# Rotating the state-space inputs in SBUF instead of in place in PSUM, with an earlier release of the PSUM bank

## The chip, the cores and the metric

One core of one Trainium2 chip runs the whole kernel. The metric is the device time of one execution in microseconds (us), the median of several runs.

## The reference, cut to what matters

The kernel computes a trunk of two pre-norm layers on 256 tokens of width 1024, all in float32. Each layer has a mixer (differential attention beside a bidirectional diagonal state-space model, gated, summed and projected) and a feed-forward part: a dense SwiGLU in layer 0, a top-2-of-8 expert SwiGLU in layer 1. The change lies in the state-space model of the mixers:

```python
for direction in range(2):
    a_bar = jnp.exp(lam * dt)                       # complex, one per state
    bu = jnp.einsum('gph,bsgh->bsgp', b_bar, uc)    # input to each complex state
    _, states = lax.associative_scan(_linear_recurrence_combine, (a_seq, bu),
                                     reverse=(direction == 1), axis=1)
    y = y + jnp.real(jnp.einsum('ghp,bsgp->bsgh', c_mat, states))
```

So every state follows x[t] = a_bar x[t-1] + bu[t] with complex a_bar. There are 32 groups of 64 states and two directions.

## The kernel before

**The recurrence.** VectorE's scan instruction is real. The kernel therefore turns each input by the phase that a_bar would have given it, scans real and imaginary parts with a real radius, and turns the result forward again. One scan step `q` (16 a layer, `PAIRS`) handles two groups: 128 states on the partitions. In the free direction lie the real and imaginary part (`r`), the direction (`d`) and 128 positions, so 512 columns in all.

**The work for one q** passes through three engines:

- TensorE, `s5_in` (L515): eight matmul passes write the inputs of the states into the PSUM bank `PV[q % 2]`. There are two such banks, so `s5_in(q)` waits on `zs_ready` for the scans of q - 2 (L518).
- GpSimd, `phase_products` (L1752): four products of 256 columns (the helper at L328, recorded as L330) for the phase table. VectorE, `phases` (L1259): a subtraction (L1264) and an addition (L1265), all in SBUF, make the table `wtab[q % 2]` of them.
- VectorE, `s5_scan` (L1267): a product into `rot2` in SBUF (L1274), a product in place in PSUM (L1275), an addition and a subtraction in place in PSUM (L1276, L1277), each behind a wait for the one before (`own.step`), then four scans of 128 columns out of PSUM into `zs` (L1284), which signal `zs_ready`.
- GpSimd, `turn_forward` (L1763): four products (L1775), then a subtraction and an addition (L1781, L1782), which make the states `xst[q % 2]`. L1775 waits for `zs_ready`; its end signals `zs_used`, for which VectorE's next scans wait. L1781 waits for `y_done`, TensorE's end with the states of q - 2.
- TensorE, `s5_out` (L527): ten matmuls with the states into `PY`.

**The order around it** is written out by hand. In the mixer's loop over s (8 turns a layer, L1363 on VectorE) VectorE does: the low part of a weight tile (`split_static`, L1199: all in SBUF, 2048 columns), the row maximum of a tile of attention scores (L1290), `s5_scan(2s)`, `phases(2s+1)`, the softmax factors (L1295, L1297), `s5_scan(2s+1)`, the attention weights (L1304, two SBUF tensors), `phases(2s+2)`. GpSimd does for each q `phase_products(q+1)` and then `turn_forward(q)`. TensorE does in turn s: `s5_in(2s)`, half of the scores, `s5_in(2s+1)`, the other half, the transposes of the attention weights of s - 1 (L564, behind L1304), a weight tile's projection, the head product of s - 1 (behind the evacuation L929 on ScalarE), `s5_out(2s-2)`, `s5_out(2s-1)`. ScalarE takes the exponentials (L916) after the row maximum, the evacuations of gates (L911), then L929. All matmuls but the transposes are recorded as L458.

Of the kernel before, what the change touches and what calls it, by code (L numbers as in the profile page):

```python
# [18 lines left out]
P = 128  # L19
# [81 lines left out]
def build(nc, x, norm_mix, w_in, attn_lambda, attn_subln, ssm_lam_re, ssm_lam_im, ssm_log_dt, ssm_b_re, ssm_b_im,  # L101
# [4 lines left out]
    MUL, ADD, SUB = ALU.mult, ALU.add, ALU.subtract  # L106
    ctx = ExitStack()
    with ctx:
# [3 lines left out]
        def sem(name):  # L112
            return ctx.enter_context(nc.semaphore(name))
# [31 lines left out]
        def area(start, size):  # L145
            return ssm[:, start:start + size]
# [5 lines left out]
        w16t = area(10496, 512).rearrange("p (r j c) -> p r j c", r=2, c=8)  # L152
        TMP = 11008
        wtab = [area(TMP + 512 * i, 512).rearrange("p (r c) -> p r c", r=2) for i in range(2)]
        rot2 = area(TMP + 1792, 512).rearrange("p (r c) -> p r c", r=2)
        zs = area(TMP + 2304, 512).rearrange("p (r c) -> p r c", r=2)
        po1 = area(TMP + 2816, 512).rearrange("p (r c) -> p r c", r=2)
# [33 lines left out]
        v_ready = sem("v_ready")  # L191
        mats_ready, blocks_ready, bbt_ready, cbm_ready = sem("mats_ready"), sem("blocks_ready"), sem("bbt_ready"), sem("cbm_ready")
        ct_ready, bzero_ready, small_tabs = sem("ct_ready"), sem("bzero_ready"), sem("small_tabs")
        pv_full, wtab_ready, php_ready = sem("pv_full"), sem("wtab_ready"), sem("php_ready")
        zs_ready, zs_used, states_ready, y_done = sem("zs_ready"), sem("zs_used"), sem("states_ready"), sem("y_done")
        max_ready, exp_ready, w_ready, wt_tr, wt_ready = sem("max_ready"), sem("exp_ready"), sem("w_ready"), sem("wt_tr"), sem("wt_ready")
        o_ready, avar_ready, aroot_ready, a_ready = sem("o_ready"), sem("avar_ready"), sem("aroot_ready"), sem("a_ready")
# [130 lines left out]
        def phase_product(tt, dst, l, q, r1, r16):  # L328

            return tt(dst.rearrange("p (d a c) -> p d a c", d=2, a=8),  # L330
                      w1t[:, r1, q::PAIRS, :].unsqueeze(2).broadcast_to([P, 2, 8, 16]),
                      w16t[:, r16, q::PAIRS, :].unsqueeze(3).broadcast_to([P, 2, 8, 16]), MUL)
# [123 lines left out]
        def _(pe):  # L456
            def mm(o, a, b, start, stop):
                return pe.matmul(o, a, b, start=start, stop=stop)  # L458
# [56 lines left out]
            def s5_in(l, q):  # L515

                if 16 * l + q >= 2:
                    pe.wait_ge(zs_ready, 16 * l + q - 1)  # L518
                b, r0 = q // 2, (q % 2) * 64
                v = PV[q % 2][:, :].rearrange("p (r d c) -> p r d c", r=2, d=2)  # L520
                for d in range(2):
                    for r in range(2):
                        rhs = ut2[r0:r0 + 64, b, :] if d == 0 else ut2[r0:r0 + 64, b, ::-1]
                        m = mm(v[:, r, d, :], bbt[r0:r0 + 64, d, r, b, :], rhs, True, True)
                m.then_inc(pv_full, 1)
# [48 lines left out]
            def mixer(l):  # L574
# [50 lines left out]
                for s in range(8):  # L625
                    s5_in(l, 2 * s)
                    scores(l, s, 0)
                    s5_in(l, 2 * s + 1)
                    scores(l, s, 1)
                    if s > 0:  # L630
                        weights_t(l, s - 1)
                    proj(t + 8 + s, l, 4 + s // 2, 4 * (s % 2), s % 2 == 0, s % 2 == 1)
                    if s == 0:
                        wait_read(pe, (l, "cb", 0))
                        pe.wait_ge(pj_free[1], pj_read(l, 3))
                    if s > 0:
                        head_out(l, s - 1)
                        s5_out(l, 2 * s - 2)
                        s5_out(l, 2 * s - 1)
# [553 lines left out]
        def _(dve):  # L1193
            own = Order(dve, dve_own)
            tt, ts, stt = dve.tensor_tensor, dve.tensor_scalar, dve.scalar_tensor_tensor
# [71 lines left out]
            def s5_scan(l, q):  # L1267

                n = 16 * l + q
                v = PV[q % 2][:, :].rearrange("p (r c) -> p r c", r=2)  # L1270
                w = wtab[q % 2]
                dve.wait_ge(pv_full, n + 1)
                dve.wait_ge(wtab_ready, n + 1)
                own.step(tt(rot2, v[:, ::-1, :], w[:, 1:2, :].broadcast_to([P, 2, 256]), MUL))  # L1274
                own.step(tt(v, v, w[:, 0:1, :].broadcast_to([P, 2, 256]), MUL))  # L1275
                own.step(tt(v[:, 0, :], v[:, 0, :], rot2[:, 0, :], ADD))  # L1276
                own.step(tt(v[:, 1, :], v[:, 1, :], rot2[:, 1, :], SUB))  # L1277
                if n > 0:
                    dve.wait_ge(zs_used, n)
                for r in range(2):  # L1280
                    for d in range(2):
                        half = slice(d * P, (d + 1) * P)
                        j = 32 * l + d * PAIRS + q
                        m = dve.tensor_tensor_scan(zs[:, r, half], par[:, RAD2, j:j + 1].broadcast_to([P, P]),  # L1284
                                                   v[:, r, half], 0.0, MUL, ADD)
                m.then_inc(zs_ready, 1)

            def row_max(l, j):
# [43 lines left out]
            def mixer(l):  # L1332
# [30 lines left out]
                for s in range(8):  # L1363
                    split_static(t + 10 + s)
                    row_max(l, s)
                    s5_scan(l, 2 * s)
                    phases(l, 2 * s + 1)
                    softmax_factors(l, s)
                    s5_scan(l, 2 * s + 1)
                    weights(l, s)  # L1370
                    if s < 7:
                        phases(l, 2 * s + 2)
# [291 lines left out]
        def _(pool):  # L1664
            own = Order(pool, pool_own)
            tt = pool.tensor_tensor
# [85 lines left out]
            def phase_products(l, q):  # L1752


                if 16 * l + q > 0:
                    pool.wait_ge(wtab_ready, 16 * l + q)
                if 16 * l + q >= 2:
                    pool.wait_ge(zs_used, 16 * l + q - 1)
                for dst, (r1, r16) in zip([wtab[q % 2][:, 0, :]] + php, ((0, 0), (1, 1), (0, 1), (1, 0))):
                    m = phase_product(tt, dst, l, q, r1, r16)  # L1760
                m.then_inc(php_ready, 1)
# [27 lines left out]
            for l in range(2):  # L1789
                if l == 1:  # L1790
                    pool.wait_ge(y_done, PAIRS)
                    load_matrices(1)
                    pool.wait_ge(at_lo_ready, at_count(0, "m", 3))
                    phasors(1)
                build(l)
                if l == 0:
                    pool.wait_ge(b_laid, 2)
                    phasors(0)
                pool.wait_ge(blocks_ready, l + 1)
                pool.wait_ge(mats_ready, 2 * l + 2)  # L1800
                for xs in xst:
                    pool.memset(xs[:, :, 0, 0:1], 0.0)
                    pool.memset(xs[:, :, 1, P:P + 1], 0.0)
                phase_products(l, 0)
                for q in range(PAIRS):
                    if q + 1 < PAIRS:
                        phase_products(l, q + 1)
                    turn_forward(l, q)
# [42 lines left out]
```

## Time and profile before

| | |
|---|---|
| median of 3 runs | 1603.72 us (1603.38 to 1605.17) |
| the profiled execution, its own time | 1603.38 us |
| its span, first to last instruction | 1601.5 us |
| busy, share of the span | TensorE 92%, VectorE 78%, ScalarE 56%, GpSimd 25% |
| mean granted TensorE clock | 0.97 |
| the scan loops | 111 to 245 us (layer 0), 577 to 697 us (layer 1) |

Busy shares are means over the whole span. GpSimd works almost only in the mixers, so its 25% says little of them. In the profile PE is TensorE's matmuls and PEld its weight loads, DVE is VectorE, ACT ScalarE, POOL GpSimd. A time in brackets behind a row is the engine's idle time before it and what ended it. Names such as `raw`, `bank`, `qk` are buffers with the numbers left out: `raw` holds `rot2`, `wtab`, `zs` and the states in SBUF, `php_last` is also in SBUF, `bank` is PSUM.

### The profile page before, as it was taken

How to read it: one execution, taken by the hardware profiler on the slowest of the kernel's cores; microseconds unless marked ns; L12 is line 12 of the kernel's file. 1: busy time of each engine (PE TensorE's matmuls, PEld its weight loads, DVE VectorE, ACT ScalarE, POOL GpSimd, SP SyncE). 2: the span in 40 equal slices, each digit the busy share in tenths (PEclk: the TensorE clock that was granted, in tenths of full speed). 3: DMA queues.
4: the chain of work that ended last, by engine and by line, in shares of the span. 5: the costliest groups of instructions: out<-in, count | busy, mean ns of one | idle time of the engine just before them, and what ended most of it. 6: DMA issues, size and time to landing. Idle time of an engine off the chain costs nothing.

```text
span 1601.5 us, 21844 instructions
## 1 busy us (share of the span) xinstructions
PE 1481.2 (92%) x7397; PEld 1199.2 (75%) x7397; DVE 1241.9 (78%) x1315; ACT 895.2 (56%) x970; POOL 395.3 (25%) x502
## 2 busy tenths in 40 slices
PE   2789898999998989989799999999999999999996
PEld 1666667888886766668688788887888878888784
DVE  5668895755445689867588988889888898888985
ACT  3543324544446533244376777767776677766774
POOL 4689993760000289930000000000000000000000
PEclk9898999999999999999799999999999999999998
DMA  7431215465554512149299999999999999999980
GB/s 207 133 131 53 70 63 151 152 210 183 186 195 137 164 54 79 54 140 322 80 366 366 328 363 329 356 362 319 363 328 355 362 319 364 329 355 338 343 292 27
DMA packets 269002, 373.48 MB, mean 233 GB/s; under 512 B 12944, under 2 KB 215952, under 8 KB 268816
## 3 DMA queue, kind: packets, MB, share of 16 engines
q1 hardware_dynamic: 265376, 366.47, 67.7%
q0 software_dynamic: 1280, 3.16, 1.0%
q10 hardware_dynamic: 2288, 3.11, 0.7%
q8 instruction: 32, 0.52, 0.1%
q14 instruction: 26, 0.21, 0.0%
HBM read 371.65 MB, written 1.05 MB: 233 GB/s over the span
## 4 chain that ended last, share of the span: by engine, by line
PE 71%; DVE 15%; ACT 5%; issue 4%; POOL 3%; DMA 1%; ACTq 0%; DVEq 0%; POOLq 0%
PE bank L458 68%; DVE lo L1199 4%; ACT hi L862 2%; DVE raw L1284 2%; PE bank L476 1%; DVE raw L1265 1%; PE bank L792 1%; DMA subln<-in_attn_subln_dram 1%; DVE raw L1264 1%; POOL raw L330 1%; DVE bank L1275 1%; DVE raw L1274 1%; DVE at_lo L1610 1%; DVE at_lo L1579 1%; POOL raw L1671 1%
## 5 line engine op out<-in xcount | busy, mean ns | idle before, releaser
L1199 DVE TENSOR_TENSOR lo<-raw,hi 128x2048 fp32r<-128x2048 f32 x347 | 806.6, 2329 | 175.4 <-ACT hi L862 165.9
L862 ACT ACTIVATE hi<-raw 128x2048 fp32r<-128x2048 f32 x347 | 662.7, 1914 | 91.3 <-PE bank L458 90.7
L458 PE MATMUL bank<-hi,at_hi 128*128 128x512 f32 x1280 | 519.8, 406 | 32.4 <-DVE lo L1199 8.9
L458 PE MATMUL bank<-hi,at_lo 128*128 128x512 f32 x1280 | 505.0, 395 | 0.0
L458 PE MATMUL bank<-lo,at_hi 128*128 128x512 f32 x1280 | 504.6, 394 | 0.0
L458 PEld LDWEIGHTS bank<-hi,at_hi 128*128 128x128 f32 x1280 | 244.3, 191 | 86.0 <-issue 25.9
L458 PEld LDWEIGHTS bank<-hi,at_lo 128*128 128x128 f32 x1280 | 243.5, 190 | 52.6
L458 PEld LDWEIGHTS bank<-lo,at_hi 128*128 128x128 f32 x1280 | 244.7, 191 | 46.5
L458 PE MATMUL bank<-hi,ht_hi 128*128 128x512 f32 x440 | 172.7, 392 | 4.4 <-DVE ht_lo L1511 3.5
L458 PE MATMUL bank<-hi,ht_lo 128*128 128x512 f32 x440 | 171.8, 390 | 0.0
L458 PE MATMUL bank<-lo,ht_hi 128*128 128x512 f32 x440 | 171.8, 390 | 0.0
L458 PE MATMUL bank<-raw 128*32 128x128 f32 (+2 forms) x896 | 127.2, 291 | 15.3 <-DVE raw L1284 14.6
L1107 ACT ACTIVATE ht_hi<-bank 128x256 fp32r<-128x256 f32 (+1 forms) x99 | 40.5, 409 | 162.4 <-PE bank L792 122.7
L1775 POOL TENSOR_TENSOR raw<-raw 128x256 f32<-128x256 f32 x128 | 128.5, 1033 | 9.0 <-issue 5.1
L458 PEld LDWEIGHTS bank<-raw 128*32 128x32 f32 (+2 forms) x896 | 93.4, 137 | 49.8 <-issue 34.2
L458 PEld LDWEIGHTS bank<-hi,ht_hi 128*128 128x128 f32 x440 | 82.7, 188 | 24.9 <-DVE ht_lo L1511 6.1
L458 PEld LDWEIGHTS bank<-hi,ht_lo 128*128 128x128 f32 x440 | 82.9, 188 | 17.4
L458 PEld LDWEIGHTS bank<-lo,ht_hi 128*128 128x128 f32 x440 | 82.9, 188 | 16.9
L916 ACT ACTIVATE qk<-bank,small 128x256 f32<-128x256 f32 x32 | 14.9, 470 | 133.5 <-DVE small L1291 133.5
L1511 DVE TENSOR_TENSOR ht_lo<-bank,ht_hi 128x256 fp32r<-128x256 f32 (+1 forms) x99 | 44.5, 449 | 41.6 <-ACT ht_hi L1107 41.6
L1670 POOL TENSOR_TENSOR raw<-raw,par 128x1024 f32<-128x1024 f32 x6 | 18.3, 3044 | 200.4 <-ACT raw L990 173.2
L330 POOL TENSOR_TENSOR raw<-raw 128x256 f32<-128x256 f32 x96 | 63.4, 688 | 11.2 <-DVE raw L1265 11.2
(222 smaller groups left out, 1194.6 us busy)
## 6 DMA issues: line engine op xcount, KB each, us to landing
raw<-in_moe_w_dram SPq DMA_DIRECT2D x528, 512.0 KB, 5.4
raw<-in_ffn_w_dram SPq DMA_DIRECT2D x66, 512.0 KB, 4.3
raw<-in_w_in_dram SPq DMA_DIRECT2D x64, 512.0 KB, 4.7
raw<-in_w_branch_dram SPq DMA_DIRECT2D x16, 512.0 KB, 4.0
raw<-in_w_out_dram SPq DMA_DIRECT2D x16, 512.0 KB, 4.6
raw<-in_w_glu_dram SPq DMA_DIRECT2D x4, 512.0 KB, 4.1
xres<-in_x_dram SPq DMA_DIRECT2D x1, 1024.0 KB, 5.1
areg<-in_norm_mix_dram ACTq DMA_DIRECT2D x2, 512.0 KB, 7.7
```

What stands on the lines that cost most here:

```text
L330: return tt(dst.rearrange("p (d a c) -> p d a c", d=2, a=8), w1t[:, r1, q::PAIRS, :].unsqueeze(2).broadcast_to([P, 2, 8, 16]), w16t[:, r16 ...
L458: return pe.matmul(o, a, b, start=start, stop=stop)
L476: last = pe.transpose(bank[:, i * rows:(i + 1) * rows], src, ident[0:rows, 0:rows])
L792: m = pe.transpose(TR[0][:, f * P:(f + 1) * P], v_flat[:, FC + f * P:FC + (f + 1) * P], ident)
L862: act.activation(hi[:, slot, :], src, ACT.Copy).then_inc(hi_ready, 1)
L1107: act.activation(ht_hi[:, :, 0:cols], TR[0][:, 0:2 * cols].rearrange("p (f s) -> p f s", f=2), ACT.Copy).then_inc(ht_hi_ready, 1)
L1199: tt(lo[:, slot, :], src, hi[:, slot, :].bitcast(f32), SUB).then_inc(lo_ready, 1)
L1264: tt(w[:, 0, :], w[:, 0, :], php[0], SUB)
L1284: m = dve.tensor_tensor_scan(zs[:, r, half], par[:, RAD2, j:j + 1].broadcast_to([P, P]), v[:, r, half], 0.0, MUL, ADD)
L1511: tt(ht_lo[:, :, 0:cols], TR[0][:, 0:2 * cols].rearrange("p (f s) -> p f s", f=2), ht_hi[:, :, 0:cols].bitcast(f32), SUB).then_inc(ht_lo_r ...
L1670: tt(t1, a, b_re, MUL)
L1775: m = tt(dst, z[:, :, half], w[:, r:r + 1, half].broadcast_to([P, 2, P]), MUL)
```

## The change

A new buffer `rot1` in SBUF, 512 columns, holds the first product, which was made in place in PSUM. The two products no longer wait for each other; the second one signals a new semaphore, `pv_free`. The addition and the subtraction now read `rot1` and `rot2` and write `rot1`, without a wait between them; the scans read `rot1`. `s5_in` on TensorE waits on `pv_free` where it waited on `zs_ready`. GpSimd gets one more wait, on `pv_free`, ahead of `phase_products`.

```diff
+        rot1 = area(TMP + 1280, 512).rearrange("p (r c) -> p r c", r=2)
...
             def s5_in(l, q):
                 if 16 * l + q >= 2:
-                    pe.wait_ge(zs_ready, 16 * l + q - 1)
+                    pe.wait_ge(pv_free, 16 * l + q - 1)
...
                 dve.wait_ge(pv_full, n + 1)
                 dve.wait_ge(wtab_ready, n + 1)
-                own.step(tt(rot2, v[:, ::-1, :], w[:, 1:2, :].broadcast_to([P, 2, 256]), MUL))
-                own.step(tt(v, v, w[:, 0:1, :].broadcast_to([P, 2, 256]), MUL))
-                own.step(tt(v[:, 0, :], v[:, 0, :], rot2[:, 0, :], ADD))
-                own.step(tt(v[:, 1, :], v[:, 1, :], rot2[:, 1, :], SUB))
+                tt(rot1, v, w[:, 0:1, :].broadcast_to([P, 2, 256]), MUL)
+                tt(rot2, v[:, ::-1, :], w[:, 1:2, :].broadcast_to([P, 2, 256]), MUL).then_inc(pv_free, 1)
+                dve.wait_ge(pv_free, n + 1)
+                tt(rot1[:, 0, :], rot1[:, 0, :], rot2[:, 0, :], ADD)
+                own.step(tt(rot1[:, 1, :], rot1[:, 1, :], rot2[:, 1, :], SUB))
                 if n > 0:
                     dve.wait_ge(zs_used, n)
...
                         m = dve.tensor_tensor_scan(zs[:, r, half], par[:, RAD2, j:j + 1].broadcast_to([P, P]),
-                                                   v[:, r, half], 0.0, MUL, ADD)
+                                                   rot1[:, r, half], 0.0, MUL, ADD)
...
                 if 16 * l + q >= 2:
+                    pool.wait_ge(pv_free, 16 * l + q - 1)
                     pool.wait_ge(zs_used, 16 * l + q - 1)
```

## Rows read from the trace of the kernel before

**Rows 1.** The page's chain that ended last, share of the span by engine.
```profile
PE 71%; DVE 15%; ACT 5%; issue 4%; POOL 3%; DMA 1%; ACTq 0%; DVEq 0%; POOLq 0%
```
**Rows 2.** Windows of both scan loops: length, each engine's busy us, clock, DMA.
```profile
111.00:245.00 134.00, 116.46 (x667) 86.43 (x666) 116.81 (x208) 37.10 (x87) 124.74 (x156) 0.91 0.19 64
577.00:697.50 120.50, 110.93 (x652) 82.58 (x652) 103.88 (x183) 33.57 (x81) 114.66 (x144) 0.94 0.15 53
```
**Rows 3.** Timeline of VectorE, one turn of the loop: start, us, line, operation.
```profile
604.73 0.42 DVE L1264 TENSOR_TENSOR raw<-raw 128x256 f32<-128x256 f32 x1
605.08 0.94 DVE L1265 TENSOR_TENSOR raw<-raw,php_last 128x256 f32<-128x256 f32 x1
...
606.54 0.68 DVE L1274 TENSOR_TENSOR raw<-bank,raw 128x512 f32<-128x512 f32 x1
...
607.99 0.43 DVE L1276 TENSOR_TENSOR bank<-bank,raw 128x256 f32<-128x256 f32 x1
...
608.92 1.35 DVE L1284 TENSOR_TENSOR_SCAN raw<-par,bank 128x128 f32<-128x128 f32 x4
610.19 0.72 DVE L1304 SCALAR_TENSOR_TENSOR qk<-qk,small 128x256 f32<-128x256 f32 x1
612.00 0.94 DVE L1264 TENSOR_TENSOR raw<-raw 128x256 f32<-128x256 f32 x1 [1.09 <-POOL php_last L330]
612.87 0.96 DVE L1265 TENSOR_TENSOR raw<-raw,php_last 128x256 f32<-128x256 f32 x1
613.75 2.82 DVE L1199 TENSOR_TENSOR lo<-raw,hi 128x2048 fp32r<-128x2048 f32 x1
...
618.74 0.43 DVE L1276 TENSOR_TENSOR bank<-bank,raw 128x256 f32<-128x256 f32 x1
...
619.68 1.35 DVE L1284 TENSOR_TENSOR_SCAN raw<-par,bank 128x128 f32<-128x128 f32 x4
```
**Rows 4.** Timeline of GpSimd in the same turn and just behind it.
```profile
604.86 3.12 POOL L1775 TENSOR_TENSOR raw<-raw 128x256 f32<-128x256 f32 x4 [0.16 <-issue]
...
608.75 0.72 POOL L1782 TENSOR_TENSOR raw<-raw 128x256 f32<-128x256 f32 x1
609.44 1.95 POOL L330 TENSOR_TENSOR raw<-raw 128x256 f32<-128x256 f32 x3
...
611.93 5.24 POOL L1775 TENSOR_TENSOR raw<-raw 128x256 f32<-128x256 f32 x4
...
612.63 0.92 POOL L1775 TENSOR_TENSOR raw<-raw 128x256 f32<-128x256 f32 x1
...
618.63 1.78 POOL L330 TENSOR_TENSOR raw<-raw 128x256 f32<-128x256 f32 x3
620.37 0.62 POOL L330 TENSOR_TENSOR php_last<-raw 128x256 f32<-128x256 f32 x1
621.16 3.11 POOL L1775 TENSOR_TENSOR raw<-raw 128x256 f32<-128x256 f32 x4 [0.18 <-issue]
624.95 0.73 POOL L1781 TENSOR_TENSOR raw<-raw 128x256 f32<-128x256 f32 x1 [0.67 <-PE bank L458]
```
**Rows 5.** Both engines at layer 0's end, where GpSimd had been idle.
```profile
240.10 0.46 DVE L1304 SCALAR_TENSOR_TENSOR qk<-qk,small 128x256 f32<-128x256 f32 x1
...
240.31 2.88 POOL L1775 TENSOR_TENSOR raw<-raw 128x256 f32<-128x256 f32 x4 [0.94 <-DVE raw L1284]
```
**Rows 6.** All instances of two lines: ns minimum/median/maximum, starts, shapes.
```profile
L1274 DVE TENSOR_TENSOR raw<-bank,raw x32: 677/678/694, 115.0 to 688.6; 128x512 f32<-128x512 f32 x32
...
L1284 DVE TENSOR_TENSOR_SCAN raw<-par,bank x128: 393/394/420, 117.4 to 691.9; 128x128 f32<-128x128 f32 x128
```
**Rows 7.** TensorE's head product in the timeline; windows behind it (clock third from last).
```profile
619.92 0.71 PE L458 MATMUL bank<-vreg,qk 128*128 128x128 f32 x4 [2.14 <-ACT qk L929]
...
622.00:624.00 2.00, 2.00 (x10) 1.33 (x10) 1.93 (x5) 1.06 (x2) 2.00 (x4) 0.50 0.00 0
```
**Rows 8.** GpSimd's waits, 105 to 700 us: total us, times, longest.
```profile
POOL raw L1781 <- PE bank L458: 4.9, 6, 1.3
```

More of the change, by code:

```diff
@@ L193, in build @@
         ct_ready, bzero_ready, small_tabs = sem("ct_ready"), sem("bzero_ready"), sem("small_tabs")
-        pv_full, wtab_ready, php_ready = sem("pv_full"), sem("wtab_ready"), sem("php_ready")
+        pv_full, pv_free, wtab_ready, php_ready = sem("pv_full"), sem("pv_free"), sem("wtab_ready"), sem("php_ready")
         zs_ready, zs_used, states_ready, y_done = sem("zs_ready"), sem("zs_used"), sem("states_ready"), sem("y_done")
```

## The prediction

> **What bounds the kernel now.** I read the page first. The chain that ended last is mostly TensorE with VectorE behind it [rows 1], but that is a mean over unlike stages, and the change touches only the state-space scans. So I took the windows of the two layers' scan stretches next [rows 2]. There GpSimd, a quarter of the span on the whole page, is busy 124.74 of 134.00 us in layer 0 and 114.66 of 120.50 us in layer 1, more than VectorE (116.81, 103.88), and the DMA share is only 0.15 to 0.19. This stretch is 16% of the span, and GpSimd and VectorE set its pace together. What I then want to see is the hand-over between them, so I read one turn of the loop over s (two scans, `q` even and `q` odd) on both engines, 604.86 to 621.16 us [rows 3, 4]: a period of 16.30 us.
>
> In that period GpSimd never stops. It turns an even scan forward (L1775 four times, L1781, L1782), makes the four phase products of the next even scan (L330), turns the odd scan forward, makes the next odd scan's products. VectorE meets it twice. At 612.00 VectorE, which has waited 1.09 us, gets the phase products and starts `phases` [rows 3]. At 621.16 GpSimd starts L1775, 0.13 us after the scans on VectorE end (619.68 + 1.35 = 621.03), while its own last product ended at 620.99 [rows 3, 4]. So there are two halves. Even half, 604.86 to 611.93 (7.07 us): GpSimd alone sets it, VectorE has 1.09 us to spare. Odd half, 611.93 to 621.16 (9.23 us): both are full and arrive within 0.04 us of each other.
>
> **What two SBUF inputs cost beside GpSimd.** The same instruction has two prices. L1264, all operands in SBUF, takes 0.42 us at 604.73, where it begins before GpSimd's L1775, and 0.94 us at 612.00 beside it; L1265 takes 0.94 and 0.96 [rows 3]. L1304, two SBUF tensors, takes 0.72 us beside L330 [rows 3] and 0.46 us at 240.10, where GpSimd sits idle until 240.31 [rows 5]. L1274, with one input in PSUM and one in SBUF, takes 677 to 694 ns in all 32 places whatever GpSimd does, and the scans, whose data comes from PSUM, 393 to 420 ns in all 128 [rows 6]. GpSimd pays too: the L1775 beside L1264 takes 0.92 us where L1781 takes 0.73, and three L330 take 1.95 us beside L1304 against 1.78 us without [rows 4]. The engines take turns. From 612.00 on: L1264 ends at 612.94; the L1775 beside it ends 0.61 later (612.63 + 0.92 = 613.55); L1265 ends 0.28 after that (613.83). So a round is 0.88 us beside a 0.73 us GpSimd operation, and 0.77 us beside L330, which is 0.11 shorter (0.62 against 0.73).
>
> The Trainium skill has the rule behind this (SBUF — State Buffer, Who interferes with whom): a DVE instruction with two SBUF inputs contends with a GpSimd instruction that reads SBUF, and one with at most one SBUF input does not. The trace agrees for L1264, L1304 and L1274.
>
> **The change part by part.**
>
> Two multiplications. Both forms keep one PSUM and one SBUF input, so each costs what L1274 costs, 0.68 us; the second one's 0.70 us in PSUM goes. The wait between them goes as well. They take 607.99 - 606.54 = 1.45 us now [rows 3]. L1265 starts 0.35 us after L1264 (605.08 - 604.73), which lasts 0.42, so without a wait operations overlap by 0.07 [rows 3]. New: 0.61 + 0.68 + 0.04 for the wait that stays = 1.33, a gain of 0.12 us a scan. The Trainium skill (VectorE: DVE Perf Modes, The DRAIN you can't avoid) has it that chained operations gain nothing by dropping the semaphore between them; the overlap of L1264 and L1265 speaks against that here, and by that rule the gain would be nothing.
>
> Two additions. Until now their inputs were a PSUM bank and `rot2` (0.43 us, row of 607.99). Now they are `rot1` and `rot2`, both SBUF: the form of L1264. Free of GpSimd 0.42 us, beside it the round of 0.88 or 0.77.
>
> Four scans. Their data was in PSUM; now it is `rot1`, and the radius `par`, spread over the row, is in SBUF too: two SBUF tensors. No scan in the trace has that. Bounds: nothing extra (0.32 us from scan to scan, (1.35 - 0.39)/3), or the full round. Below nothing I exclude: the waits and sizes are the same and L1264 against the PSUM addition differ by 0.01 us. I take the full round, since L1304, also another kind of instruction than tensor_tensor, behaves as L1264 does.
>
> The waits. `pv_free` on VectorE replaces one own wait. On GpSimd it stands ahead of the `zs_used` wait of the same value, which is signalled only after the scan that follows that `pv_free`: it costs nothing. On TensorE `s5_in` may start at the end of the multiplications instead of the scans, about 2 us sooner. TensorE waited 2.14 us for ScalarE's evacuation after the projection [rows 7], so what it gains mostly goes into that later wait. I give it nothing but what is said below.
>
> **The sum, even half** (times from L1775's start). VectorE reaches the additions at 3.01 (607.99 - 604.86 - 0.12). GpSimd's fourth L1775 ends at 3.12. Then they take turns: addition ends 3.39, L1781 3.99, addition 4.26, L1782 4.86, scan 5.13, L330 5.62, scan 5.89, L330 6.38, scan 6.65, L330 7.14, scan 7.41, last L330 7.90, and L1304 ends 8.17. (A VectorE operation ends 0.27 after GpSimd's; GpSimd's ends 0.60 or, for L330, 0.49 after VectorE's.) The odd L1775 starts at 7.86 instead of 7.07: +0.79. L1304 now also holds up the first L1775 and so `phases`, by 0.17.
>
> **Odd half** (from its L1775). VectorE reaches the additions at 6.81 - 0.12 + 0.17 = 6.86. L1782 ends at 6.91. Then: addition 7.18, L330 7.67, addition 7.94, L330 8.43, scan 8.70, L330 9.19, scan 9.46, last L330 9.95, scan 10.22; GpSimd has nothing left, so the last scan ends at 10.54. With the 0.13 of the hand-over the next L1775 starts at 10.67 instead of 9.23: +1.44.
>
> A full turn: +2.23 us. There are 7 in each of 2 layers: +31.2. The last scan of a layer meets two GpSimd operations: its scans end at 5.13 + 0.96 = 6.09 instead of 5.41 (610.27 - 604.86, by the turn shown), +0.68, twice, +1.3. The first scan of a layer runs with GpSimd idle: -0.12, twice, -0.2. In six places L1781 waited for TensorE's outputs, 4.9 us in all [rows 8]. The row maximum that starts that path will come 1.3 us earlier against it (odd half +1.44, of which 0.17 ahead of the maximum), more than most of those waits, so I take the 4.9 off. Sum: 31.2 + 1.3 - 0.2 - 4.9 = +27.4 us. The profiled execution took 1603.38 us, its span 1601.5, so 1.9 us lie around the span. It becomes 1630.8; the median of the runs is 0.34 above the profiled one, so 1631 us, 1.7% slower.
>
> **Rivals.** A measurement of this kernel can tell about 0.2%, 3.2 us, from no change.
>
> (a) Only the additions take turns; the scans read their broadcast without the shared way. For it: no scan here shows otherwise. Against it: L1304. Even half: L1782 ends 4.86 instead of 4.61, +0.25. Odd half: additions and L330 take turns twice, the products end 0.36 later but then the hand-over gap is gone: +0.25. 14 turns give +7, and about 2 of the 4.9 go: 1609 us.
>
> (b) Nothing contends. Then the odd half wins the 0.12 less what GpSimd, ending at 620.99, lets through: 0.1 in 14 turns, 1602 us, not to be told from no change. Against it: L1264's two prices.
>
> (c) The other side, faster: nothing contends, and TensorE's earlier `s5_in` carries through its whole chain, so that L1781 never waits. That needs TensorE to be 0.67 us sooner at L1781 [rows 4], though the 2.14 us wait hangs on VectorE's row maximum and not on `s5_in` [rows 7]. It gives 1.6 + 4.9 = 6.5 us: 1597 us. It decides only if the contention costs under about 0.2 us a turn.
>
> (d) Worse than forecast: TensorE becomes late. Its next transposes wait for L1304, which comes 2.1 us later (8.17 against 6.05), so it idles ahead of the projection as well as behind it. After the idle before 619.92 the granted clock is 0.50, the lower level of 1.2 GHz, at 622 to 624 us [rows 7]. There head products to L1781 take 5.03 us (619.92 to 624.95). If the projection is slowed too, I estimate another 1 us in each of 14 turns: 1645 us. Against it: the period gives TensorE 2 us more.
>
> **How the numbers follow.** Forecast 0.66; (a) 0.12; (d) 0.12; (b) 0.06; (c) 0.04. The range goes from (a), 1608, to a little above (d), 1650; only (b) and (c) and a worse (d) are outside. Alone, the likeliest case spans 1622 to 1640: 0.6 us a turn either way for errors in the turns. Faster by over 0.2%: (c), 0.04 and a little of (b), 0.05. Within: the rest of (b) and some of (a), 0.08. Slower: 0.87.
>
> **What the profile after would show.** The first addition at about 0.4 us still, the second at about 0.9; the scans at a mean of 0.65 to 0.85 us instead of 0.39; the multiplications at 0.68; GpSimd's operations beside them at about 0.9 (L1781, L1782) and 0.8 (L330); the period near 18.5 us; VectorE no longer waiting 1.09 us for the phase products, and GpSimd waiting about 0.7 us for the odd-half scans; all of the loss between 111 and 245 us and between 577 and 700 us, nothing elsewhere. The forecast is wrong if the scans stay at 0.39 us (a), if the additions do as well (b), or if L1781 waits longer for TensorE (d).

## The result, and the profile after

The changed kernel takes 1629.62 us, the median of 4 runs (1627.60 to 1633.96), against 1604.40 us for the kernel before in the same comparison: a ratio of 1.0153, 95% interval 1.0135 to 1.0173. It is 25.2 us slower; 27.4 us were forecast, 1631 us. The profiled execution has a span of 1628.2 us against 1601.5.

In the changed kernel line numbers have moved: GpSimd's products of the phase table are L331, its turn forward is L1778, L1784 and L1785; VectorE's two products are L1275 and L1276, the addition and subtraction L1278 and L1279, the scans L1286, the attention weights L1306, the low part of a weight tile L1200. The second window of [rows 2] starts at 577 us, 5.7 us behind the start of layer 1's loop, so the windows here go exactly from GpSimd's first turn forward of a layer (L1775, L1778) to the end of its last. The columns are those of [rows 2]; the first two rows are the kernel before, the last two the changed one:

```profile
118.85:244.68 125.83, 114.60 (x656) 85.16 (x656) 109.15 (x195) 35.77 (x81) 120.41 (x152) 0.92 0.18 59
571.26:696.78 125.52, 112.16 (x656) 83.47 (x656) 109.44 (x195) 35.28 (x80) 120.32 (x152) 0.95 0.15 51
119.70:256.98 137.28, 113.77 (x642) 85.11 (x640) 131.62 (x195) 35.68 (x80) 129.55 (x152) 0.89 0.16 55
585.61:723.02 137.41, 112.09 (x657) 84.31 (x656) 131.74 (x195) 35.97 (x81) 129.37 (x152) 0.93 0.14 47
```

VectorE has gone from 109.15 and 109.44 us to 131.62 and 131.74, now ahead of GpSimd, with 195 instructions in each loop before and after. Where that time sits shows in one turn of VectorE's timeline, to be held beside [rows 3]. GpSimd turns the even scan forward from 603.73 us on and the odd one from 611.22:

```profile
605.30 0.68 DVE L1275 TENSOR_TENSOR raw<-bank,raw 128x512 f32<-128x512 f32 x1
605.90 0.68 DVE L1276 TENSOR_TENSOR raw<-bank,raw 128x512 f32<-128x512 f32 x1
606.61 0.42 DVE L1278 TENSOR_TENSOR raw<-raw 128x256 f32<-128x256 f32 x1
606.95 0.95 DVE L1279 TENSOR_TENSOR raw<-raw 128x256 f32<-128x256 f32 x1
607.93 2.91 DVE L1286 TENSOR_TENSOR_SCAN raw<-par,raw 128x128 f32<-128x128 f32 x4
610.76 0.77 DVE L1306 SCALAR_TENSOR_TENSOR qk<-qk,small 128x256 f32<-128x256 f32 x1
611.46 0.94 DVE L1265 TENSOR_TENSOR raw<-raw 128x256 f32<-128x256 f32 x1
...
618.07 0.43 DVE L1278 TENSOR_TENSOR raw<-raw 128x256 f32<-128x256 f32 x1
618.41 0.84 DVE L1279 TENSOR_TENSOR raw<-raw 128x256 f32<-128x256 f32 x1
619.29 2.43 DVE L1286 TENSOR_TENSOR_SCAN raw<-par,raw 128x128 f32<-128x128 f32 x4
```

Four scans take 2.91 and 2.43 us where they took 1.35, and the second addition 0.95 and 0.84 where it took 0.43. `phases` (L1265) starts as soon as L1306 lets it; the 1.09 us of waiting for the phase products are gone. GpSimd in the same turn, beside [rows 4]:

```profile
603.73 3.01 POOL L1778 TENSOR_TENSOR raw<-raw 128x256 f32<-128x256 f32 x4 [0.73 <-issue]
606.81 0.80 POOL L1784 TENSOR_TENSOR raw<-raw 128x256 f32<-128x256 f32 x1
607.58 0.91 POOL L1785 TENSOR_TENSOR raw<-raw 128x256 f32<-128x256 f32 x1
608.44 2.12 POOL L331 TENSOR_TENSOR raw<-raw 128x256 f32<-128x256 f32 x3
610.52 0.73 POOL L331 TENSOR_TENSOR php_last<-raw 128x256 f32<-128x256 f32 x1
611.22 5.41 POOL L1778 TENSOR_TENSOR raw<-raw 128x256 f32<-128x256 f32 x4
...
618.08 2.34 POOL L331 TENSOR_TENSOR raw<-raw 128x256 f32<-128x256 f32 x3
620.39 0.73 POOL L331 TENSOR_TENSOR php_last<-raw 128x256 f32<-128x256 f32 x1
621.85 3.01 POOL L1778 TENSOR_TENSOR raw<-raw 128x256 f32<-128x256 f32 x4 [0.73 <-issue]
```

The even half takes 611.22 - 603.73 = 7.49 us (7.07 before), the odd half 621.85 - 611.22 = 10.63 us (9.23 before), the turn 18.12 instead of 16.30. In the odd half GpSimd is done at 621.12 and waits 0.73 us for the scans. In the changed kernel it has no wait for TensorE ahead of L1784 left; before there were six, 4.9 us [rows 8].

One scan step in which GpSimd is idle shows that the SBUF form is not slow by itself. This is the first step of layer 0 on VectorE's timeline:

```profile
117.39 0.43 DVE L1278 TENSOR_TENSOR raw<-raw 128x256 f32<-128x256 f32 x1
117.73 0.42 DVE L1279 TENSOR_TENSOR raw<-raw 128x256 f32<-128x256 f32 x1
118.19 1.37 DVE L1286 TENSOR_TENSOR_SCAN raw<-par,raw 128x128 f32<-128x128 f32 x4
```

For the comparisons below I use the **loop length**: from GpSimd's first L1778 of a layer (L1775 before) to the end of its last L1785 (L1782 before), the sum of both layers, always of the one profiled execution. Before: 125.83 + 125.52 = 251.4 us. After: 137.28 + 137.41 = 274.7 us, so 23.3 of the 26.7 us between the two spans lie there. Of the other 3.4 us, 0.9 lie ahead of the first loop, 2.1 between the loops and 0.5 behind the second.

### The profile page after: what moved, and what is told of

Same layout as the page of the kernel before. It is cut to its first block, busy times and chain, and to the rows that moved or that the text cites. A ratio compares the mean times of both kernels' runs of the same rounds, so it can differ in the third digit from the quotient of the medians.

```text
span 1628.2 us, 21844 instructions
## 1 busy us (share of the span) xinstructions
PE 1486.5 (91%) x7397; PEld 1203.3 (74%) x7397; DVE 1285.3 (79%) x1315; ACT 896.0 (55%) x970; POOL 413.5 (25%) x502
## 4 chain that ended last, share of the span: by engine, by line
PE 67%; DVE 21%; issue 5%; ACT 4%; POOL 2%; DMA 1%; ACTq 0%; DVEq 0%; POOLq 0%
PE bank L459 64%; DVE lo L1200 4%; DVE raw L1286 4%; ACT hi L863 2%; DVE raw L1279 2%; DVE raw L1266 2%; PE bank L477 1%; DVE raw L1275 1%; DVE raw L1276 1%; DVE raw L1265 1%; DMA subln<-in_attn_subln_dram 1%; PE bank L793 1%; POOL raw L1673 1%; DVE at_lo L1612 1%; DVE qk L1306 1%
## 5 line engine op out<-in xcount | busy, mean ns | idle before, releaser
L1200 DVE TENSOR_TENSOR lo<-raw,hi 128x2048 fp32r<-128x2048 f32 x347 | 805.6, 2326 | 177.2 <-ACT hi L863 173.6
L459 PE MATMUL bank<-hi,at_hi 128*128 128x512 f32 x1280 | 526.9, 412 | 32.1 <-DVE lo L1200 8.9
L459 PE MATMUL bank<-hi,at_lo 128*128 128x512 f32 x1280 | 510.9, 399 | 0.0
L459 PE MATMUL bank<-lo,at_hi 128*128 128x512 f32 x1280 | 509.7, 398 | 0.0
L459 PEld LDWEIGHTS bank<-hi,at_hi 128*128 128x128 f32 x1280 | 247.7, 194 | 87.1 <-issue 25.9
L1778 POOL TENSOR_TENSOR raw<-raw 128x256 f32<-128x256 f32 x128 | 129.4, 1039 | 18.0 <-issue 12.9
L459 PE MATMUL bank<-raw 128*32 128x128 f32 (+2 forms) x896 | 120.0, 283 | 7.9 <-DVE raw L1276 7.3
L459 PEld LDWEIGHTS bank<-raw 128*32 128x32 f32 (+2 forms) x896 | 89.6, 134 | 37.5 <-issue 29.8
L1286 DVE TENSOR_TENSOR_SCAN raw<-par,raw 128x128 f32<-128x128 f32 x128 | 80.6, 688 | 1.1
L331 POOL TENSOR_TENSOR raw<-raw 128x256 f32<-128x256 f32 x96 | 73.2, 787 | 11.3 <-DVE raw L1266 11.3
```

The source lines that it names most:

```text
L331: return tt(dst.rearrange("p (d a c) -> p d a c", d=2, a=8), w1t[:, r1, q::PAIRS, :].unsqueeze(2).broadcast_to([P, 2, 8, 16]), w16t[:, r16 ...
L1200: tt(lo[:, slot, :], src, hi[:, slot, :].bitcast(f32), SUB).then_inc(lo_ready, 1)
L1778: m = tt(dst, z[:, :, half], w[:, r:r + 1, half].broadcast_to([P, 2, P]), MUL)
```

## The experiments

Ratios are to the kernel before, timed in the same comparison (medians of 1604.4 to 1606.4 us), with 95% intervals.

### e1: only the additions have two SBUF inputs

```diff
-                tt(rot1[:, 0, :], rot1[:, 0, :], rot2[:, 0, :], ADD)
-                own.step(tt(rot1[:, 1, :], rot1[:, 1, :], rot2[:, 1, :], SUB))
+                tt(v[:, 0, :], rot1[:, 0, :], rot2[:, 0, :], ADD)
+                own.step(tt(v[:, 1, :], rot1[:, 1, :], rot2[:, 1, :], SUB))
...
-                                                   rot1[:, r, half], 0.0, MUL, ADD)
+                                                   v[:, r, half], 0.0, MUL, ADD)
```

with `s5_in` waiting on `zs_ready` again.

> The two additions read rot1 and rot2 (both SBUF) but write into the PSUM bank, and the scans read PSUM as before the change; the bank is released after the scans. Only 2 of the 6 operations a scan step have two SBUF inputs. Theory T1 (every VectorE instruction with two SBUF tensors takes turns with GpSimd, the scans cost most): 1607 to 1611 us, scans 0.39 us, second addition about 0.9. Rival T2 (the additions are what costs, the scans are slowed only by being behind them): near the changed kernel, over 1620 us. Rival T3 (the write into SBUF is what contends, not the second input): additions at 0.43 us and about 1603 us.

Measured: 1610.82 us, ratio 1.0049 (1.0031 to 1.0068). Loop length 260.5 us, 9.1 above before. All instances of the three lines, nanoseconds minimum, median and maximum:

```profile
L1278 DVE TENSOR_TENSOR bank<-raw x32: 432/434/976, 117.3 to 699.1; 128x256 f32<-128x256 f32 x32
L1279 DVE TENSOR_TENSOR bank<-raw x32: 426/854/960, 117.6 to 699.6; 128x256 f32<-128x256 f32 x32
L1286 DVE TENSOR_TENSOR_SCAN raw<-par,bank x128: 394/396/422, 118.1 to 701.5; 128x128 f32<-128x128 f32 x128
```

The additions pay although they write PSUM: it is the inputs that count. The scans are back at 0.39 us. T1 holds, T2 and T3 do not.

### e2: only the scans have two SBUF inputs

```diff
-                tt(rot2, v[:, ::-1, :], w[:, 1:2, :].broadcast_to([P, 2, 256]), MUL).then_inc(pv_free, 1)
+                tt(v, v, w[:, 1:2, :].broadcast_to([P, 2, 256]), MUL).then_inc(pv_free, 1)
                 dve.wait_ge(pv_free, n + 1)
-                tt(rot1[:, 0, :], rot1[:, 0, :], rot2[:, 0, :], ADD)
-                own.step(tt(rot1[:, 1, :], rot1[:, 1, :], rot2[:, 1, :], SUB))
+                tt(rot1[:, 0, :], rot1[:, 0, :], v[:, 1, :], ADD)
+                own.step(tt(rot1[:, 1, :], rot1[:, 1, :], v[:, 0, :], SUB))
```

with `s5_in` waiting on `zs_ready` again.

> The second product is made in place in PSUM, so the additions have one PSUM and one SBUF input and write SBUF; the scans read SBUF as in the change; the bank is released after the scans. Only the 4 scans have two SBUF inputs. T1: additions 0.43 us in all 32 places although they write SBUF, scans about 0.75 us beside GpSimd, 1614 to 1622 us. T2: near 1604 us. A scan from SBUF that is slow by itself would show over 0.39 us in the first step of each layer too, where GpSimd is idle.

Measured: 1618.55 us, ratio 1.0086 (1.0070 to 1.0103). Loop length 267.1 us, 15.8 above before. All instances, in the same columns:

```profile
L1279 DVE TENSOR_TENSOR raw<-raw,bank x32: 414/414/416, 118.6 to 707.0; 128x256 f32<-128x256 f32 x32
L1286 DVE TENSOR_TENSOR_SCAN raw<-par,raw x128: 391/769/885, 119.0 to 709.4; 128x128 f32<-128x128 f32 x128
```

With one input in PSUM the additions take 0.41 us in every place, though they write SBUF. The scans carry the larger part, and the fastest of them, 391 ns, are as fast as out of PSUM. What a scan costs was left between two bounds in the prediction, and it lies near the upper one.

### e4: no instruction with two SBUF inputs

The experiment before, with the additions writing back into PSUM in place and the scans reading there:

```diff
-                tt(rot1[:, 0, :], rot1[:, 0, :], v[:, 1, :], ADD)
-                own.step(tt(rot1[:, 1, :], rot1[:, 1, :], v[:, 0, :], SUB))
+                tt(v[:, 1, :], rot1[:, 0, :], v[:, 1, :], ADD)
+                own.step(tt(v[:, 0, :], rot1[:, 1, :], v[:, 0, :], SUB))
...
-                                                   rot1[:, r, half], 0.0, MUL, ADD)
+                                                   v[:, 1 - r, half], 0.0, MUL, ADD)
```

> First product into SBUF, second in place in PSUM, additions read one of each and write PSUM, scans read PSUM: no instruction has two SBUF inputs, and both waits that the change drops stay dropped. T1: no turns with GpSimd; 0.12 us a scan step saved, most of it hidden behind GpSimd: 1601 to 1603.5 us against 1604.4. Rival T6 (dropping a wait between VectorE operations gains nothing): 1604.4 us and the second product starting 0.72 us after the first. Rival T7 (the first product or PSUM traffic slows something): over 1606 us.

Measured: 1605.44 us, ratio 1.0004 (0.9992 to 1.0016). The whole loss is gone; the gain that T1 foresaw is not seen. Two products of VectorE, GpSimd's timeline from one even turn forward to the next, and then GpSimd's list of waits over both layers (total us, times, longest) bear on why:

```profile
608.01 0.68 DVE L1275 TENSOR_TENSOR raw<-bank,raw 128x512 f32<-128x512 f32 x1
608.61 0.68 DVE L1276 TENSOR_TENSOR bank<-bank,raw 128x512 f32<-128x512 f32 x1
```

```profile
605.62 3.15 POOL L1778 TENSOR_TENSOR raw<-raw 128x256 f32<-128x256 f32 x4
...
621.70 0.73 POOL L1778 TENSOR_TENSOR raw<-raw 128x256 f32<-128x256 f32 x1
```

```profile
POOL raw L1784 <- PE bank L459: 7.4, 7, 1.9
```

The second product starts 0.60 us after the first, not 0.72, so dropping a wait does save VectorE time, and the turn shown takes 16.08 us instead of 16.30. But L1784 now waits 7.4 us for TensorE instead of 4.9. Loop length 252.5 us against 251.4. T6's time came true, its condition did not.

### e3: the bank released late

```diff
-                    pe.wait_ge(pv_free, 16 * l + q - 1)
+                    pe.wait_ge(zs_ready, 16 * l + q - 1)
```

in the changed kernel, and nothing else.

> The change with TensorE's s5_in waiting for the scans again instead of for pv_free; nothing else. T1: the early release is worth nothing, since TensorE then waits for the attention weights behind the scans and for ScalarE: within 2 us of the changed kernel (1629.6), the period of a turn 18.12 us as in the change. Rival T4 (the early release won something that hid part of the loss): 1633 us or more. Rival T5 (TensorE writing a bank early costs): under 1626 us.

Measured: 1632.84 us, ratio 1.0170 (1.0151 to 1.0188). Loop length 279.6 us, 4.9 above the changed kernel's.

```profile
POOL raw L1784 <- PE bank L459: 9.6, 7, 2.0
```

T1's "within 2 us" is missed, and T4's 1633 us all but reached. The 3.2 us between the medians alone would not settle it, since the intervals of the two ratios overlap; the loop length and the waits point to T4. GpSimd's list of waits has the row above: without the early release L1784 waits 9.6 us for TensorE, with it never.

### e5, e6, e7, e10: TensorE's outputs ahead of the waiting head product

One line moved on TensorE, in four kernels:

```diff
-                        head_out(l, s - 1)
                         s5_out(l, 2 * s - 2)
+                        head_out(l, s - 1)
                         s5_out(l, 2 * s - 1)
```

The kernel before with this move (e5):

> The kernel before, with one line moved on TensorE: the outputs of the even scan, s5_out(2s-2), go ahead of the head product that waits 2.14 us for ScalarE. Tests whether the 4.9 us that GpSimd's L1781 waits for TensorE are a cost of that order. Theory T8: those waits vanish, 1598 to 1601 us. Rival T9: TensorE's later head product delays ScalarE and the next turn instead: 1604 us or more.

Measured: 1604.57 us, ratio 0.9994 (0.9986 to 1.0003). L1781's waits for TensorE are gone, as T8 says, and the loop length is 247.4 us, 3.9 below before. But T8's total, 1598 to 1601 us, did not come, and T9's did: in the profiled executions the time outside the loops is 1355.4 us here and 1350.2 before. More on that behind the last of the four.

The kernel of e4 with this move (e6):

> The kernel without an instruction of two SBUF inputs in the rotation (e4) with the same move on TensorE. In e4 a turn free of TensorE's lateness takes 16.08 us against 16.30, but L1784 waits 7.4 us for TensorE. T8: those waits vanish and the saved VectorE waits come through: 1595 to 1599 us, faster than both kernels. Rival T9: as e4, 1604 to 1606 us.

Measured: 1602.73 us, ratio 0.9986 (0.9977 to 0.9994). Loop length 246.2 us, 5.2 below before. This is faster than the kernel before, by a little, and less than T8 expected. The same move alone (e5) has a loop of 247.4 us, so the dropped waits of VectorE add 1.2 us to what the move gives. VectorE now waits for GpSimd's last product before its phase tables (7.1 us in 14 waits in layer 0), and GpSimd's own 16.1 us of work a turn is the floor:

```profile
600.12 3.15 POOL L1778 TENSOR_TENSOR raw<-raw 128x256 f32<-128x256 f32 x4
603.35 0.73 POOL L1784 TENSOR_TENSOR raw<-raw 128x256 f32<-128x256 f32 x1
604.03 0.73 POOL L1785 TENSOR_TENSOR raw<-raw 128x256 f32<-128x256 f32 x1
604.72 1.78 POOL L331 TENSOR_TENSOR raw<-raw 128x256 f32<-128x256 f32 x3
...
607.23 5.23 POOL L1778 TENSOR_TENSOR raw<-raw 128x256 f32<-128x256 f32 x4
...
616.23 3.14 POOL L1778 TENSOR_TENSOR raw<-raw 128x256 f32<-128x256 f32 x4
```

From 600.12 to 616.23 GpSimd has no idle time.

The changed kernel with this move (e7), and the kernel of e3 with it (e10):

> The changed kernel with s5_out(2s-2) ahead of the waiting head product on TensorE. In the change L1784 never waits for TensorE, so there is nothing to win: 1.015 to 1.018 of the kernel before, as the change. If TensorE's later head product costs anything it is above.

> The changed kernel with s5_in waiting for the scans (e3) and s5_out(2s-2) ahead of the head product. Theory T4a (the early release is worth only what it takes off L1784's wait for TensorE, 9.6 us in e3): the waits are gone here too, and the time is the change's within 2 us, below e3. Rival T4b (the early release is worth something else, as an earlier projection): as e3, 1.017 or more of the kernel before, with L1784 not waiting.

Measured: 1634.46 us, ratio 1.0172 (1.0157 to 1.0187), and 1625.39 us, ratio 1.0122 (1.0103 to 1.0141; its runs scatter from 1622.11 to 1635.26). Both have a loop length of 274.5 us, the changed kernel's 274.7 within 0.2, and no wait of L1784 for TensorE. So inside the loops the early release is worth only what it takes off those waits (T4a).

The totals do not follow T4a. The second kernel, e10, was forecast within 2 us of the changed kernel and is some 5 us faster by the ratios (the intervals overlap a little), and 9 us faster than e7, with intervals that do not meet. No trace shows where: the profiled execution of e10 is the slowest of its six, 1635.26 us, about as long as that of e7, 1634.69. The mean granted clock does not account for it either: an execution of e10 with 0.961 took 1624.92 us, one of e7 with 0.961 took 1630.83. What the early release is worth to the whole kernel therefore stays open.

The moved line also seems to have a price outside the loops. These are the first 100 us behind the second loop in the changed kernel and in e7 (clock third from last):

```profile
723.02:823.02 100.00, 85.28 (x411) 71.27 (x412) 65.39 (x124) 45.68 (x54) 0.00 (x0) 0.90 0.63 211
722.85:822.85 100.00, 87.40 (x396) 72.48 (x395) 60.95 (x121) 39.90 (x50) 0.01 (x1) 0.82 0.61 206
```

The granted clock there is 0.86 in e5, 0.87 in e6 and 0.82 in e7 and e10, and 0.88 to 0.90 in the eight kernels without the move. From the second loop's end to the end of the span the four take 906.3 to 910.0 us, the eight 901.8 to 905.2. That is of the order of what the move gains in the loops, but there is one profiled execution of each kernel, and why the clock is lower there is not shown. The loop length alone may therefore flatter e5 and e6.

### e8, e9: GpSimd's products left out

In both kernels GpSimd makes the phase products only for q = 0 and 1 of each layer:

```diff
+                if q < 2:
                     for dst, (r1, r16) in zip([wtab[q % 2][:, 0, :]] + php, ((0, 0), (1, 1), (0, 1), (1, 0))):
                         m = phase_product(tt, dst, l, q, r1, r16)
+                else:
+                    m = pool.memset(zero_mark, 0.0)
                 m.then_inc(php_ready, 1)
```

> The kernel before, with GpSimd's four phase products left out from q = 2 on (the table stays that of the first two steps, so the states are not those of the reference). The base for e9. VectorE or TensorE then sets the pace: 1575 to 1590 us.

> The changed kernel with the same products left out (same part of the computation missing). T1 (the loss is turns with GpSimd's reads, nothing in the SBUF form itself): the odd half's additions and scans meet an idle GpSimd and run at 0.42 and 0.39 us, the even half's additions meet two operations: 0 to 8 us above e8, not 25. Rival T10 (scans and additions out of SBUF cost by themselves): 20 us or more above e8.

Measured: 1582.67 us, ratio 0.9855 (0.9842 to 0.9869), for the kernel before, and 1583.86 us, ratio 0.9875 (0.9854 to 0.9896), for the changed one. Loop lengths 228.7 and 233.4 us. The same change that costs 25.2 us (23.3 by the loops) costs 1.2 (4.7 by the loops) once GpSimd reads SBUF only in a part of the turn. VectorE's timeline in e9, the scans of the odd half and then of the even half:

```profile
607.87 1.37 DVE L1286 TENSOR_TENSOR_SCAN raw<-par,raw 128x128 f32<-128x128 f32 x4
...
613.05 2.27 DVE L1286 TENSOR_TENSOR_SCAN raw<-par,raw 128x128 f32<-128x128 f32 x4
```

The scans at 607.87 meet an idle GpSimd and take 1.37 us for four, those at 613.05 meet L1787 and L1788 (the same two operations as L1784 and L1785) and take 2.27. T10 falls.

## Why the prediction came out as it did, step by step

**Two SBUF inputs make VectorE and GpSimd take turns.** Shown, for tensor_tensor and for the scans, each by itself, and by taking GpSimd's part away. (The Trainium skill, SBUF — State Buffer, Who interferes with whom, counts inputs and not outputs: 0.41 us always with one SBUF input and an SBUF output, 0.85 us in the median with two SBUF inputs and a PSUM output; the trace agrees.)

**The odd half.** Forecast 10.67 us, measured 10.63. GpSimd's products end at 9.90 (9.95), the scans at 10.50 (10.54), GpSimd waits 0.73 (0.72).

**The even half.** Forecast 7.86 us, measured 7.49. The term of the sum that was mis-sized most is the round of a scan with L330: I took 0.77 us, as for an addition or L1304; it is 0.69 (608.44 to 610.52 for three). GpSimd pays 0.11 us for a scan, not 0.19. From the first of these products to the odd turn forward this is 2.78 us where the sum has 3.04. The other 0.11 us lie ahead: the four L1778 take 3.01 us, and I had set 3.12. Over 14 turns the half is 5.2 us too much. In the odd half the shorter rounds hardly show, because the second addition ends later than forecast (8.03 us for 7.94), and the scans behind it take 2.47 us instead of 2.60.

**What is taken off for TensorE.** This step failed in its reason. I gave the early release nothing and took off all 4.9 us because the row maximum would come earlier against L1781. The late release (e3) shows the opposite: with the same additions and scans, L1784 waits 9.6 us, and the loops are 4.9 us longer; it is the early `s5_in` that removes the waits. And they had not cost 4.9: turns before took 16.54 us on the mean (from the first even turn forward of a layer to its last, 7 turns, 115.91 us in layer 0 and 115.64 in layer 1) against 16.30 in a turn without such a wait, which is 3.3 us in 14 turns.

**The small terms.** The last scans of a layer: forecast +0.68, and the part of the loop behind the last even turn forward grew by 0.55 and 0.59. The two products without a wait start 0.60 us apart, forecast 0.61. The first scan step, with GpSimd idle, got 0.25 us shorter from the start of the first product (L1275, before L1274) to the scans' end (119.56 - 116.08 = 3.48, before 118.70 - 114.97 = 3.73), not 0.12: I had left out that the wait between addition and subtraction goes as well (0.34 us apart instead of 0.47). That the overlap is real, and not hidden in the trace, also shows in the 16.08 us turn; these float32 operations of 256 and 512 columns do gain by a dropped wait. The sentence of the Trainium skill (VectorE: DVE Perf Modes, The DRAIN you can't avoid) that chaining without semaphores does not skip the pause between operations rests on tensor_copy, and the same section says that an operation that is not held starts earlier; the trace agrees with the latter, 0.60 us from start to start where an operation lasts 0.68.

**The place of the loss.** Forecast: nothing outside the loops. Measured: 23.3 us inside, 3.4 us outside in the profiled pair. Part of it follows from the change: TensorE now ends a loop later behind the last states, and GpSimd waits for it 4.4 us instead of 3.4 ahead of the next layer's loads. The rest I can't assign.

In sum, in the loops: 14 x 1.82 = 25.5 for the turns, less 3.3 for TensorE's lateness, plus 1.1 at the two ends, 23.3 us; forecast for the same parts 31.2 - 4.9 + 1.3 = 27.6 (the 0.2 us of a layer's first scans lie ahead of the loop). So the sum was 4.3 us too high inside the loops and had nothing for the 3.4 us outside them. That its total, 27.4 us, comes so near the 26.7 us between the two spans is in part luck: the two errors cancel.

**The rivals.** (a), only additions contend, would have been 1609 us; the kernel made that way takes 1610.8, so its price was right and its condition false. (b), nothing contends, 1602 us: the kernel made that way takes 1605.4, no different from before. (c), faster, needs that nothing contends and that L1781 never waits, which e6 has: it got 0.14%, not 6.5 us, and most of that is the moved line. (d), a slower TensorE, did not come: VectorE's attention weights now hold TensorE up before its transposes (33.1 us in 15 waits of its matmuls, 0.6 us in one before), as (d) said, but L1784 never waits. In the turn shown the clock beside such a wait stays at 1.00 (windows of the changed kernel, clock third from last; the wait ends at 611.59):

```profile
610.00:612.00 2.00, 1.52 (x14) 1.11 (x11) 2.00 (x4) 0.00 (x0) 2.00 (x3) 1.00 0.00 0
612.00:614.00 2.00, 2.00 (x11) 1.62 (x10) 2.00 (x3) 0.00 (x0) 2.00 (x4) 1.00 0.05 12
```

The clock over a loop did fall, from 0.92 and 0.95 to 0.89 and 0.93, so it is lower elsewhere (0.50 and 0.53 between 127 and 131 us). A turn does not hang on it: its mean is 18.12 us in layer 0 and 18.13 in layer 1.

## What to carry to other kernels

Before moving an operand of VectorE from PSUM to SBUF, count the SBUF inputs of each instruction that will read it, and look at what GpSimd does at that time: an instruction that goes from one SBUF input to two pays for each GpSimd operation it meets, and GpSimd pays back. The trace of the kernel before can price this by instructions of the same form that run once beside GpSimd and once without. And a wait for an engine that is only late by its order of work is worth less than its sum in the list of waits: here 4.9 us of waits were worth 3.3 us of turns, and 9.6 us were worth 4.9 us of loop. A line moved to end such waits must be judged by the whole kernel too: e5 gained 3.9 us in the loops and nothing that the total shows.

## What the runs showed of the hardware beyond that

The price is not symmetric. What VectorE pays beside GpSimd depends little on the size of its instruction: a scan of 128 columns goes from 0.39 to about 0.77 us, an addition of 256 columns from 0.42 to 0.95, and L1199 with 2048 columns from 2.28 to 2.82. What GpSimd's operation pays depends on it much: 0.11 us beside the scan, 0.19 beside the addition, and 2.05 beside L1199 (one L1775 takes 2.78 us instead of 0.73). So many short instructions with two SBUF inputs hurt VectorE, a long one hurts GpSimd.
